# Norms of two blocks and one output projection moved beside the last attention head, block order 0, 1, 4, 2, 3, no barrier behind attention

**Trace summary.** The page is one execution under the profiler, slowest core; times in us unless marked ns, Lnnn a source line. Parts: engine busy times, 40 slices in busy tenths (PEclk is TensorE's granted clock), DMA queues, the critical chain, the costliest instruction groups (busy, mean ns, idle before and its releaser), DMA issues.

```text
span 2620.4 us, 38690 instructions; the slowest of 8 cores (2610.7 to 2620.4 us)
## 1 busy us (share of the span) xinstructions
PE 2129.6 (81%) x10777; PEld 929.4 (35%) x10777; DVE 1686.7 (64%) x2874; ACT 1938.0 (74%) x2321; POOL 468.9 (18%) x408
## 2 busy tenths in 40 slices
PE   3656556662269999999999999999688699999985
PEld 1222222220134343434343434353244345555542
DVE  2898989999755454545454545431356489898975
ACT  3778778898569999999999999989455455444420
POOL 4333333553200202020202020200100011011000
PEclk9877777875569999999999999999889899999998
DMA  6322232220200021000001000023100334233206
GB/s 141 49 37 40 41 46 33 37 33 5 34 13 8 7 27 33 8 11 8 11 8 11 8 11 7 11 65 55 52 1 1 32 45 53 25 45 37 25 9 129
DMA packets 110091, 81.83 MB, mean 31 GB/s; under 512 B 62208, under 2 KB 102656, under 8 KB 109888
## 3 DMA queue, kind: packets, MB, share of 16 engines
q0 software_dynamic: 83056, 46.67, 14.1%
q1 hardware_dynamic: 26832, 32.68, 6.3%
HBM read 117.54 MB, written 8.46 MB: 48 GB/s over the span
## 4 chain that ended last, share of the span: by engine, by line
PE 49%; ACT 17%; DVE 17%; issue 12%; DMA 2%; POOL 1%; DVEq 1%; ACTq 0%; SPq 0%; POOLq 0%
PE psum L1038 13%; ACT arena L1455 12%; PE psum L1050 11%; PE psum L1244 7%; PE psum L1258 4%; PE psum L904 3%; DVE arena L1654 3%; DVE arena L1777 3%; DVE arena L2089 2%; DMA arena<-w_in 2%; PE psum L1195 1%; PE psum L919 1%; PE psum L1176 1%; PE psum L1178 1%; DVE arena L2073 1%
## 5 line engine op out<-in xcount | busy, mean ns | idle before, releaser
L1455 ACT ACTIVATE arena<-psum,arena 128x1024 bf16<-128x1024 f32 x1024 | 1058.1, 1114 | 33.7 <-PE psum L1038 24.1
L1038 PE MATMUL psum<-arena 128*128 128x512 bf16 x2048 | 612.4, 380 | 14.2 <-ACT arena L1455 7.8
L1050 PE MATMUL psum<-arena 128*128 128x512 bf16 x2048 | 608.0, 379 | 1.3 <-ACT arena L1455 0.4
L1549 ACT ACTIVATE arena<-psum,arena 128x410 f32<-128x410 f32 (+1 forms) x220 | 150.3, 695 | 258.7 <-PE psum L1244 219.0
L1244 PE MATMUL psum<-arena 128*128 128x412 bf16 (+1 forms) x1760 | 323.9, 337 | 5.5 <-DVE arena L2089 2.0
L2089 DVE SCALAR_TENSOR_TENSOR arena<-psum,arena 128x410 f32<-128x410 f32 (+1 forms) x440 | 274.7, 643 | 46.5 <-ACT arena L1549 23.0
L1050 PEld LDWEIGHTS psum<-arena 128*128 128x128 bf16 x2048 | 199.4, 97 | 248.6 <-issue 10.7
L904 PE MATMUL psum<-arena 128*128 128x512 bf16 (+1 forms) x1008 | 249.5, 407 | 19.3 <-DVE arena L1625 13.8
L1038 PEld LDWEIGHTS psum<-arena 128*128 128x128 bf16 x2048 | 143.6, 97 | 285.3 <-issue 267.3
L1244 PEld LDWEIGHTS psum<-arena 128*128 128x128 bf16 x1760 | 169.0, 97 | 147.7 <-issue 16.1
L919 PE MATMUL psum<-arena 128*128 128x512 bf16 (+2 forms) x176 | 65.1, 476 | 166.7 <-ACT arena L1333 133.2
(11 more groups left out here) (247 smaller groups left out, 2777.3 us busy)
## 6 DMA issues: line engine op xcount, KB each, us to landing
arena<-xt POOLq DMA_DIRECT2D x20, 1024.0 KB, 10.2
arena<-w_up POOLq DMA_DIRECT2D x44, 256.0 KB, 5.2
arena<-roots SPq DMA_DIRECT2D x35, 205.0 KB, 4.3
arena<-xt SPq DMA_DIRECT2D x4, 1640.0 KB, 10.0
out<-arena SPq DMA_DIRECT2D x16, 410.0 KB, 15.9
arena<-w_down POOLq DMA_DIRECT2D x22, 256.0 KB, 10.5
arena<-w_in SPq DMA_DIRECT2D x1, 3072.0 KB, 21.4
arena<-w_in SPq DMA_DIRECT2D x1, 2048.0 KB, 14.3
```

The costliest lines, as they stand in the source:

```text
L1038: ins = pe.matmul(ps[2 * (i % 2) + half], lhsT=kt[:, t * 128:(t + 1) * 128], rhs=qt[:, q0 + 512 * half:q0 + 512 * (half + 1)], start=True, ...
L1050: ins = pe.matmul(ps[4 + half], lhsT=vv3[:, t, :], rhs=PT[i % 4][:, 512 * half:512 * (half + 1)], start=(t == 0), stop=(t == NKT - 1))
L1455: act.activation(out=PT[i % 4], in_=psum[:, b:b + 1024], func=AF.Exp, scale=RK[h][:, i % NKT:i % NKT + 1]).then_inc(ex.s, ex.tick(i))
L1549: act.activation(out=c_[:, 0:n], in_=ps[(2 * it + s) % 5][:, 1:n + 1], func=AF.Identity, scale=PP[:, fwo + 3 * chn + 1:fwo + 3 * chn + 2], ...
```

**Starting point.**

| what | value |
|---|---|
| median of 3 runs | 2627.56 us (2627.08 to 2630.32) |
| the profiled execution, its own time | 2621.96 us |
| its span on the slowest core (core 2) | 2620.4 us |
| spans of the eight cores | 2610.7 to 2620.4 us |
| mean granted TensorE clock of the cores | 0.900 to 0.907 |
| busy share: TensorE, VectorE, ScalarE, GpSimd | 81%, 64%, 74%, 18% |

**Computes.**

```python
lru_out = (hf + hb).astype(x.dtype) * jax.nn.gelu(yg)
mla_out = mla_attention(proj, cos, sin, ...)          # 8 heads, full softmax over 8192 keys
mixed = jnp.concatenate([rms_norm(lru_out, lru_out_norm), rms_norm(mla_out, mla_out_norm)], axis=-1)
x = x + mixed @ w_out
x = x + memory_cross_attention(rms_norm(x, mem_attn_norm), rms_norm(mem, mem_norm), ...)   # 4 heads, 256 keys
gu = rms_norm(x, ffn_norm) @ w_up                     # then a width-3 convolution, SwiGLU, w_down
```

**Patch.**

1. The norm of the attention output of blocks 0 and 1, and the eight projection tiles of block 0, are put into steps 96 to 127 of the last head's second query group; a tile is cut in two pieces, `ca` (the four matmuls over the recurrent half) and `c` (the four over the attention half).
2. Behind the last step a fixed list follows: the projection of block 1, the norm ahead of the memory heads for block 0, the norm of block 4. `d_steps` starts at iteration 1 and carries projection i + 1 where it had i.
3. The blocks go 0, 1, 4, 2, 3 (before: 4, 0, 1, 2, 3).
4. The last reciprocal is Ln and Exp(-1) on ScalarE in place of four VectorE reciprocals.
5. The barrier is gone; semaphores for the single data stand in its place, and four buffers have places of their own. The loop bodies of the fused stage become functions `pe_d`, `act_d`, `dve_d`, `pool_on_sq`, otherwise as they were.

```diff
+        regs[:] = [[vv_o, vv_o + NKT * 64]]
+        SQO3 = bf(4 * NMAX).rearrange("p (c t) -> p c t", c=4)
+        XSQ0 = bf(8 * NMAX).rearrange("p (k t) -> p k t", k=8)
+        DRO, DR10 = f32(NMAX), f32(NMAX)
...
+        BO = [0, 1, 4, 2, 3]
-        BO = [4, 0, 1, 2, 3] if NBK == 5 else [NBK - 1] + list(range(NBK - 1))
...
             if h == 8:
-                t = 3
+                t, t0 = 3, NKT * (NP - 1) + 32
...
+                for t, what, i in ((0, "on_sq", 0), (6, "on", 0), (7, "on_sq", 1), (8, "on_w", 0), (14, "on", 1), (16, "on_w", 1)):
+                    at.setdefault(t0 + t, []).append((what, BO[i], 0))
+                for j in range(16):
+                    at.setdefault(t0 + 9 + 22 * j // 16, []).append((("ca", "c")[j % 2], BO[0], j // 2))
                 return at
...
             yield ("out", 7, Q)
-            for c in range(4):
-                yield ("rec", 7, Q, c)
+            yield ("x1sq", BO[0], 0)
+            yield ("rec", 7, Q, "all")
+            yield from tiles("c", 1, 0, 2)
             yield ("mul", 7, Q)
+            yield ("on_sq", BO[2], 0)
+            yield ("x1sq", BO[0], 1)
+            yield from tiles("c", 1, 2, 4)
+            yield ("x1", BO[0], 0)
+            yield from tiles("c", 1, 4, 8)
+            yield ("h1", BO[0], 0)
+            yield ("on", BO[2], 0)
+            yield ("h1", BO[0], 1)
...
         def d_steps():
-            yield from tiles("on_sq", 0, 0, 1)
-            yield from tiles("on", 0, 0, 1)
-            yield from tiles("on_sq", 1, 0, 1)
-            yield from tiles("on", 1, 0, 1)
-            yield from tiles("on_w", 0, 0, 1)
-            for i in range(NBK + 3):
+            for i in range(1, NBK + 3):
                 yield from tiles("on_w", i + 1, 0, 1)
                 yield from tiles("on_sq", i + 2, 0, 1)
-                yield from head_slot(i - 1, 0, tiles("c", i, 0, 2), tiles("c", i, 2, 4) + tiles("x2sq", i - 3, 1, 2) + tiles("x2", i - 3, 0, 1))
+                yield from head_slot(i - 1, 0, tiles("c", i + 1, 0, 2), tiles("c", i + 1, 2, 4) + tiles("x2sq", i - 3, 1, 2) + tiles("x2", i - 3, 0, 1))
                 yield from tiles("hn", i - 3, 0, 1)
-                yield from head_slot(i - 1, 1, tiles("c", i, 4, 6), tiles("c", i, 6, 8))
+                yield from head_slot(i - 1, 1, tiles("c", i + 1, 4, 6), tiles("c", i + 1, 6, 8))
...
+        def pool_on_sq(pool, b):
+            q0, n = qblocks[b]
+            i = BO.index(b)
+            if i == 0:
+                pool.wait_ge(o_mul.s, o_mul.at(8 * NP - 2))
+                pool.wait_ge(side.s, side.at("hv", 8))
+            elif i == 2:
+                pool.wait_ge(o_mul.s, o_mul.at(8 * NP - 1))
+            if i:
+                pool.wait_ge(on_ss.s, on_ss.at(BO[i - 1]))
+            pool.tensor_tensor(out=SQO3[:, :, 0:n], in0=ON3[:, :, q0:q0 + n], in1=ON3[:, :, q0:q0 + n], op=ALU.mult).then_inc(
+                on_sq.s, on_sq.tick(b))
...
-            end_of_stage(pe, 2)
             pe_stage_d(pe)
...
+            elif what in ("ca", "c"):
+                if k == 0 and (what == "ca" or i):
+                    pe.wait_ge(on_done.s, on_done.at(b))
+                    if i == 0:
+                        pe.wait_ge(wol_in.s, wol_in.at("w"))
+                        pe.wait_ge(wom_in.s, wom_in.at("w"))
+                d = slice(k * 128, (k + 1) * 128)
+                if what == "ca" or i:
                     for c in range(4):
                         pe.matmul(ring(step)[:, 0:n], lhsT=WOL3[:, c, d], rhs=MIXL3[:, c, q0:q0 + n], start=(c == 0), stop=False)
+                if what == "c":
                     for c in range(4):
                         ins = pe.matmul(ring(step)[:, 0:n], lhsT=WOM3[:, c, d], rhs=ON3[:, c, q0:q0 + n], start=False, stop=(c == 3))
                     ins.then_inc(c_mm.s, c_mm.tick(b, k))
...
+                elif what == "rec" and step[3] == "all":
+                    Q = step[2]
+                    act.wait_ge(acc_out.s, acc_out.at(Q, 1))
+                    act.activation(out=RB[0:64], in_=OC[64:128], func=AF.Ln).then_inc(a_rec.s, a_rec.tick(Q, "ln"))
+                    act.wait_ge(a_rec.s, a_rec.at(Q, "ln"))
+                    act.activation(out=RB[0:64], in_=RB[0:64], func=AF.Exp, scale=-1.0).then_inc(a_rec.s, a_rec.tick(Q, "all"))
...
-            sp.wait_ge(stage_end.s, 5 * 2)
+            sp.wait_ge(pv.s, pv.at(NT_ALL - 1))
+            sp.wait_ge(side.s, side.at("hv", 8))
             x_load(sp, 2)
             x_load(sp, 3)
```

More of the change, by code:

```diff
@@ L320, in _write @@
         regs[:] = [[nt_o, nt_end], list(free_tab), list(free_xb0), list(free_kt0), list(free_kt1), list(free_qt)]
-        SQO3 = bf(4 * NMAX).rearrange("p (c t) -> p c t", c=4)
         XSQ = bf(8 * NMAX).rearrange("p (k t) -> p k t", k=8)
-        DR1, DRO, DRQ, DRD = (f32(NMAX) for _ in range(4))
+        DR1, DRQ, DRD = (f32(NMAX) for _ in range(3))
         DSQ = bf(NMAX)
@@ L509, in prologue_steps, with tiles @@
             yield ("rk", 0)
+        def tiles(what, j, lo, hi):
+            return [(what, BO[j], k) for k in range(lo, hi)] if 0 <= j < NBK else []
         def attention_steps():
@@ L612, in _write @@
         ring_no, ring_key = {}, []
-        for step in d_steps():
+        D_KINDS = ("on_sq", "on", "on_w", "ca", "c", "x1sq", "x1", "h1")
+        for step in list(attention_steps()) + list(d_steps()):
             if step[0] in BANKED:
@@ L618, in ring @@
         def ring(step):
-            return ps[6 + ring_no[step] % 2]
+            return ps[6 + ring_no[("c",) + step[1:] if step[0] == "ca" else step] % 2]
         def ring_free(e, step):
+            step = ("c",) + step[1:] if step[0] == "ca" else step
             if ring_no[step] >= 2:
@@ L754, in pool_program @@
                         pool.dma_start(out=WMH3, in_=w_mkv[:, 512:1024].rearrange("(k p) c -> p k c", p=128)).then_inc(wmv_in.s, wmv_in.tick16("w"))
[L755 to L760, removed]
+                elif what == "hw":
+                    pool_d_weights(pool)
+                elif what == "on_sq":
+                    pool_on_sq(pool, step[1])
             for step in d_steps():
                 if step[0] == "on_sq":
[L764 to L770, removed]
+                    pool_on_sq(pool, step[1])
             for r in range(NR):
@@ L1154, in pe_stage_b, with pe_d @@
                     ins.then_inc(m_mm.s, m_mm.tick("v", step[2]))
+                elif what in D_KINDS:
+                    pe_d(pe, step)
         def pe_stage_d(pe):
             for step in d_steps():
[L1158 to L1174, removed]
+                pe_d(pe, step)
+        def pe_d(pe, step):
+            what, b, k = step
+            q0, n = qblocks[b]
+            i = BO.index(b)
+            if what == "ca" or what in BANKED and (what, b) != ("c", BO[0]):
+                ring_free(pe, step)
+            if what == "on":
+                if i == 0:
+                    pe.wait_ge(side.s, side.at("hv", 8))
+                pe.wait_ge(on_sq.s, on_sq.at(b))
+                for c in range(4):
+                    ins = pe.matmul(ring(step)[:, 0:n], lhsT=ONESB[:, 0:128], rhs=SQO3[:, c, 0:n], start=(c == 0), stop=(c == 3))
+                ins.then_inc(on_ss.s, on_ss.tick(b))
+            elif what in ("ca", "c"):
+                if k == 0 and (what == "ca" or i):
+                    pe.wait_ge(on_done.s, on_done.at(b))
+                    if i == 0:
+                        pe.wait_ge(wol_in.s, wol_in.at("w"))
+                        pe.wait_ge(wom_in.s, wom_in.at("w"))
+                d = slice(k * 128, (k + 1) * 128)
+                if what == "ca" or i:
                     for c in range(4):
                         pe.matmul(ring(step)[:, 0:n], lhsT=WOL3[:, c, d], rhs=MIXL3[:, c, q0:q0 + n], start=(c == 0), stop=False)
+                if what == "c":
                     for c in range(4):
@@ L1179, in pe_stage_d @@
                     ins.then_inc(c_mm.s, c_mm.tick(b, k))
[L1180 to L1220, removed]
@@ new lines, in pe_d @@
+            elif what in ("x1", "x2"):
+                xs, ss = (x1_sq, x1_ss) if what == "x1" else (x2_sq, x2_ss)
+                pe.wait_ge(xs.s, xs.at(b, 1))
+                for kc in range(8):
+                    ins = pe.matmul(ring(step)[:, 0:n], lhsT=ONESB[:, 0:128], rhs=(XSQ if i or what == "x2" else XSQ0)[:, kc, 0:n], start=(kc == 0), stop=(kc == 7))
+                ins.then_inc(ss.s, ss.tick(b))
+            elif what == "q":
+                if k == 0:
+                    pe.wait_ge(h1_w.s, h1_w.at(b, 1))
+                    if i == 0:
+                        pe.wait_ge(wmq_in.s, wmq_in.at("w"))
+                        pe.wait_ge(wmo_in.s, wmo_in.at("w"))
+                if before(b, k):
+                    pe.wait_ge(dq.s, dq.at(*before(b, k)))
+                for kc in range(8):
+                    ins = pe.matmul(ps[0][:, 0:n], lhsT=WMQ3[:, kc, k * 128:(k + 1) * 128], rhs=h1(b, kc), start=(kc == 0), stop=(kc == 7))
```

(126 more changed lines are left out.)

115 lines of the change are left out of this document (15 added, 100 removed).

**Forecast.** ScalarE was taken to pace attention and latency the fused stage's head slots. 48 - 21 - 9.5 gave a 17.5 us gain, plus 2, less 1 us in three iterations: about 16.5 us, 2611 us, range 2600 to 2621.

**Effect.** The kernel needs nearly the same time, 0.33% less.

The changed kernel took 2620.7 us (median of 7 runs) beside 2627.87 us for the kernel before (7 runs): ratio 0.9967, 95% interval 0.9951 to 0.9983, about 8.7 us. In some executions a die runs at a lower clock; these stand in the medians, but the ratio and all that follows leave them out.

A forecast was written before the change was run, and what follows sets the result against it.

The forecast's parts named there:

- forecast to gain 2 and lose 3: Fused stage: one iteration without its projections gains 2 us; against it, a stall of 1 us in three iterations.
- Attention grows by 9.5 us: Attention: 64 projection matmuls beside about 22 steps add some 8 us, the norm's two ScalarE instructions 1.2 us.
- TensorE has 0.14 us free in each: Attention steps: 1.0 us each, set by ScalarE; four 512-column matmuls need about 0.86 us, leaving TensorE about 0.14.
- The norm's two ScalarE instructions: Beside attention: the norm's two instructions on ScalarE lengthen attention by 1.2 us.
- The first query projection starts 21 us behind the last exponential: Seam: block 1's projection 11.1 us, sum of squares 1.4, eight scalings 5.8; about 21 us, not 48.
- the 48 us that the forecast started from: Seam before the change: last exponential ends at 1855.0, first memory query projection starts at 1903.2, 48 us later.
- Two head slots take 17.3 us with or without projections: Fused stage: 17.3 us without projections, 17.4 with; latency sets them, so the iteration losing its projections gains 2 us.
- its worst case: Fused stage: each iteration waits 5 us for its scaling with TensorE at half clock; kernel 2634 us, chance of slower 0.03.
- Each projection now waits for its scaling in the same iteration: Fused stage: each projection follows its norm's scaling in the same iteration, no longer one behind; 1 us stall in three iterations.
- The rival named in the forecast: Projections stall attention's exponentials by 11 us and more, iterations wait 5 us at half clock: 2634 us; chance of slower 0.03.

**Why the prediction came out as it did.**

The forecast was 2611 us, a gain of 16.5 us; measured were 2620.7 us, and a gain of 7.2 us by the medians or 8.7 us by the ratio. The direction was right, the size about twice too large, and 2620.7 lies 0.3 us inside the stated range of 2600 to 2621. In what follows attention is the time from the start of its first exponential to that of its last, the seam runs from there to the first memory query projection, and the fused stage from there to the start of its last scaling; the figures are medians of eight cores.

The main cause is that the work taken out of the seam was not hidden where it was put. The seam behind attention fell from 48.1 to 23.1 us, but attention grew from 1094.3 to 1108.3 us and the fused stage from 205.2 to 208.9, a gain of 7.3 us in all. With the eight projection tiles of block 0 taken out of attention and put right behind it, attention fell by 11.7 us and the seam grew by 11.0: their 11.1 us of matmuls cost about the same on both sides. Against the forecast, attention lost 4.5 us more, the seam gained 2.0 less, and the fused stage, forecast to gain 2 and lose 3, lost 2.7 more.

**Attention grows by 9.5 us: too small, it was 14.0.** The reasoning was that ScalarE paces the steps, that TensorE has 0.14 us free in each, and that 8 of the tiles' 11.1 us would show. That part held: 11.7 us for the tiles less the 3.4 of a wait is 8.3. The step that failed is the wait, which the sum did not have. The first tile waits for block 0's scaling on VectorE. TensorE works in order, so the scores behind it waited too, and ScalarE stood still for 3.37 and then 1.39 us. With the tiles begun three steps later attention took 1104.9 us. With GpSimd's squares moved away from VectorE's scalings it took 1105.1 us, so the wait was mostly made by the square beside that scaling. The norm's two ScalarE instructions were put at 1.2 us, but there are two norms, of blocks 0 and 1, and they took 2.3.

**The first query projection starts 21 us behind the last exponential: it was 22.0 us on core 2.** Three terms were named for this, 11.1 us of projection, 1.4 of the sum of squares and 5.8 of scalings, and they make 18.3; the other 2.7 had no row. The scalings are the term that was off: put at eight times their mean of 0.73, they took 7.20 us, as one of them took 3.30 beside GpSimd's square. With the squares apart they took 4.54 us, and the seam was 20.4 us in place of 23.1. The seam fell by 25.0 us and not by 27, as the 48 us that the forecast started from were read on core 2, where the seam was 1.2 us longer than on the others.

**Two head slots take 17.3 us with or without projections, so the iteration that loses them gains 2 us: the step held in the main, the sum did not.** The 17.3 and 17.4 us were read on core 2; on the other seven two slots took 18.1 to 18.3 us with projections and 16.8 to 16.9 without. TensorE's work does not set the slots: 64 matmuls put back in that iteration, 11.1 us of TensorE time, left the stage at 208.6 us beside 208.9. The iteration without projections took 35.2 us (before 36.3), a gain of 1.1. But the rest of the stage, with the same work, took 65.8 us in place of 60.9. There the granted clock was 0.77, where it was 0.86 to 0.89 on seven cores before. The forecast held a price for half clock only in its worst case. In all kernels the length of that part goes with its clock: about 61 us at 0.86 and above, 64.3 to 64.8 at 0.79, 65.7 to 66.2 at 0.77, but for three cores of one kernel. What sets the clock there stays open. The added matmuls brought 61 us back on two cores of eight only, and with block 1's projection back, so that each iteration held the projections of before, it was 64.3 to 64.5 us on seven cores. One core had 64.4 us there before the change already.

**Each projection now waits for its scaling in the same iteration, 3 us in all: it did not happen.** The first three iterations took 34.4, 37.3 and 36.3 us before and 34.6, 37.3 and 36.3 after.

**What the forecast did not ask.** It had found that projections cost almost nothing in the head slots, and did not turn that round: then taking block 1's out of there into the seam can't pay either. With that projection back in the fused stage, the seam was 19.1 us, the fused stage 206.1 and the kernel 0.9915 of the kernel before (0.9889 to 0.9941), against 0.9967; by the three parts it is 6.8 us shorter than the changed kernel. No run joins this with the squares kept apart. With block 0's projection behind attention again the seam was 34.1 us, so 14.0 us of the seam's gain have other causes. Those at hand are no barrier, a reciprocal of 2.1 us on ScalarE in place of four on VectorE (6.6 us), and norms that were ready in time; no run tells these apart.

The rival named in the forecast, that the tiles stall attention by their full 11 us and more, came true in that half: they cost 11.7 us. It was priced together with waits of 5 us in each iteration that never came, and so did not carry the kernel to the other side.

**What to carry to other kernels.**

Before work is moved, ask what it costs where it stands. Beside a chain of waits that it does not lengthen it is nearly free, and moving it away gains little: here 1.1 us for 11.1 us of matmuls. Beside a loop that another engine paces it costs all that exceeds the loop's slack: here 8.3 us of the same 11.1. A piece put into an in-order queue must have its input finished by then, as its wait is handed to all behind it. Compare the longest with the median of a group of equal instructions, not the mean alone: here a mean of 0.73 us hid one scaling of 3.3 us, before and after.

**What the runs showed of the hardware.**

A scaling on VectorE with two inputs from the on-chip memory (SBUF) did not proceed while GpSimd's square ran. On core 2 of the changed kernel the square ran from 1883.24 to 1886.41 us and the long scaling from 1883.55 to 1886.85. Beside the earlier square (1829.52 to 1832.43) one ran from 1830.80 to 1832.88. Each ended 0.44 or 0.45 us behind the square. A scaling alone takes 0.64 us. A scaling that had one of its two inputs in the matmul accumulators (PSUM) took 0.65 us in the midst of a square (1921.06 to 1921.71, the square from 1919.76 to 1922.68). The other way round, a square that started beside four scalings took 4.80 us in place of 2.92. The long scaling is in the kernel before too (3.30 us).

The Trainium skill says so in "SBUF — State Buffer", section "SBUF: two separate sides": a VectorE instruction with two inputs in SBUF and a GpSimd instruction that reads SBUF need the same pair of ports, which is an exclusive lock, held by whichever starts first for its whole instruction, and the loser blocks. The traces agree in both directions. That the square waited for all four scalings in the one case (1.88 us more), and for one in the other (3.18 us in place of 2.92), no run explains.

A pause of 2.02 us in TensorE's work in the midst of attention, at a granted clock of 1.00 until then, was followed by 3.7 us at a granted clock of 0.55: four matmuls of 410 columns took 1.18 us, and the four of the second half of the tile 1.42, in place of 0.85. With a pause of 0.60 us at the same place the clock stayed at 1.00.
